# Recurrent mixer of a hybrid decoder layer: each tile's preparation and finish made in the middle of its neighbours

## The chip, the cores and the metric

The kernel runs on one NeuronCore of a Trainium2 chip. TensorE (PE in the profile, PEld for its weight loads) multiplies matrices, VectorE (DVE) and ScalarE (ACT) work on tiles in SBUF and PSUM, GpSimd (POOL) and SyncE (SP) mostly issue DMAs. Each engine runs its own instructions strictly in the order in which they were written, and waits for others on semaphores. The metric is the device time of one execution in microseconds; lower is better.

## The reference, cut to what matters

One layer of a hybrid decoder is applied to a prompt of 2048 tokens and to 8 samples of 8 new tokens. The changed part is the first quarter of the mixer, a recurrence with 4 heads of 64 channels (all in fp32):

```python
def _wkv7_step(S, inp):
    rt, wt, kt, vt, at, bt = inp
    sa = jnp.einsum('bhvk,bhk->bhv', S, at)
    S = S * wt[:, :, None, :] + sa[..., None] * bt[:, :, None, :] + vt[..., None] * kt[:, :, None, :]
    return S, jnp.einsum('bhvk,bhk->bhv', S, rt)

def rwkv7_mix(z_rw, shift0, wkv0, W, i):
    z_prev = jnp.concatenate([shift0.astype(dt)[:, None], z_rw[:, :-1]], axis=1)
    zs = z_rw + (z_prev - z_rw) * W['mu_shift'][i]              # shift
    r, k, v, xw, xa, xg = split_cols(zs, RWKV_SPLITS)
    w_log = -softplus(-(W['w0'][i] + tanh(xw) @ W['w_lora'][i])) - 0.5
    decay = exp(-exp(w_log))                                    # rates
    a = sigmoid(W['a0'][i] + xa @ W['a_lora'][i])
    g = sigmoid(xg) @ W['g_lora'][i]                            # gate
    kk = heads(k * W['k_k'][i]); kk = kk / max(norm(kk), 1e-12)
    k = k * (1.0 + (a - 1.0) * W['k_a'][i])
    S_T, y = lax.scan(_wkv7_step, wkv0, (r, decay, k, v, -kk, kk * a))
    yn = ((y - mean) * rsqrt(var + eps)) * W['lnx_g'][i] + W['lnx_b'][i]   # norm
    bonus = sum(r * k * W['r_k'][i]) * v
    return (yn + bonus) * g, S_T, z_rw[:, -1]
```

Beside it the layer has a causal convolution (31 taps), a sparse attention, an output projection, a gated feed-forward part and a gated input embedding (the last two share the stage `ffn_down`, where one line of the change lies).

## The kernel before

The stages run one after the other: `project_in`, `rwkv` (the mixer, and the prompt's convolution in TensorE's gaps), `conv_finish`, two attentions, `mix_out`, `ffn_up`, `ffn_down`. Inside `rwkv` the prompt is cut into 16 tiles of 128 tokens (two chunks of 64), then the 8 samples into 4 tiles of two samples. Every engine has one `body` that a hardware loop runs 16 times (`main`) and another loop 4 times (`samp`). A class `Steps` numbers what an engine has done: `at(name, i)` is a wait for step `name` of tile `i`, `prev(name, i)` for that of the tile before.

The order inside a tile is written by hand. First comes the front: VectorE makes the shifted inputs `zd`, `zs` from `zin` (L1634 to L1642), the raw keys and their squares; TensorE multiplies these (`kn`) and the low-rank rows (`lora`); ScalarE takes sigmoids, one square root (`rn`) and two exponentials (`pall`, `pinv`); VectorE makes `RA`, `Bc`, `Kc`. Then the middle: TensorE multiplies `Bc` with `RA` (step `L`, the first one that needs the front), and a chain of small products alternates between TensorE and the evacuations into `X`, `X2`, `XT`, `X2T` and the growing inverse `T`, up to `WU`, `R2`, `GT`, `Hs`. Then the state: for each chunk TensorE multiplies `GT` and `R2` with the state `ST`, and VectorE makes the next `St`, `ST` and, at the end, `y` (L1760). Last comes the tail: mean, variance, reciprocal, gain, bias, bonus and gate on `y` (L1763 and on), two transposes by TensorE (L1498) and the evacuation `rw_oT` by ScalarE, which a DMA stores. A recurrence binds a tile to the one before only through `ST`.

The convolution has 62 independent products a prompt tile (`conv(n)`, weights `cv_diag`); they are spread by hand over places where TensorE would wait: 10 before `kn`, 4 and 10 more before `L`, 25 between `L` and `Hs`, and the last 13 before the state. `L1330` is the helper line of nearly all these products, `L1532` that of ScalarE's, `L1622` that of VectorE's two-operand ones.

TensorE's body begins with these waits, so that a tile starts when the last one is finished:

```python
pe.wait_ge(*g["vec"].prev("out", i))
pe.wait_ge(*g["act"].prev("oT", i))
```

In `ffn_down`, VectorE waits for the gain of a norm (`fd_gain`, L1012) before it goes through the tiles, though only the last third of that stage uses it.

## Time and profile before

| | us |
|---|---|
| median of 3 runs (lowest, highest) | 6275.16 (6273.7, 6282.37) |
| the profiled execution, its own time | 6284.03 |
| its span, first to last instruction | 6282.4 |
| TensorE busy | 5030.4 (80%) |
| VectorE busy | 2545.0 (41%) |
| ScalarE busy | 1917.2 (31%) |
| granted TensorE clock, mean share of full | 0.829 |

The page cuts the span into 40 slices of 157 us. The mixer lies in slices 5 to 12; TensorE is busy there in 7 or 8 tenths of a slice, against 9 in the long products of the feed-forward stages. Matmuls are pipelined, so a busy TensorE need not be at its peak, and idle time of an engine that nobody waits for costs nothing.

### The profile page before, as it was taken

To read this page: it belongs to the slowest core of one execution; us is meant where nothing else is said; L and a number is where in the kernel's file an instruction comes from. 1 tells how busy PE (TensorE), PEld (TensorE's weight loads), DVE (VectorE), ACT (ScalarE), POOL (GpSimd) and SP (SyncE) were. 2 spreads that over 40 slices of the span, in tenths; PEclk is the share of its full clock that TensorE was granted. 3 is DMA by queue.
4 is the path that set the end of the run, shared out by engine and by line. 5 is a ranking of instruction groups with operands and counts; after the bars stand their busy time and mean duration, and the time that the engine had idled before them with its cause. 6 is when DMAs were issued, how large, how long until landed. Compare 5 with 4: busy or idle time off the path is not lost. (4 is left out here: it accounts for less than half of the span.)

```text
span 6282.4 us, 68904 instructions
## 1 busy us (share of the span) xinstructions
PE 5030.4 (80%) x25340; PEld 3786.2 (60%) x25340; DVE 2545.0 (41%) x5235; ACT 1917.2 (31%) x3177; POOL 306.3 (5%) x473
## 2 busy tenths in 40 slices
PE   8999478778765456677777627887999999899999
PEld 4445377677653234455555414576888888777877
DVE  1111155555444676677786164233222222212133
ACT  1000022222222466666576442323111111101033
POOL 0000300000000000000000100000000000000000
PEclk9999688898866555556678867898999999999999
DMA  3110300000001100000000202254121111244311
GB/s 125 55 43 34 44 8 11 11 8 11 8 5 31 50 13 12 11 9 10 3 5 4 100 0 87 89 186 136 42 54 41 41 41 41 97 148 147 113 69 63
DMA packets 316981, 314.79 MB, mean 50 GB/s; under 512 B 145115, under 2 KB 266425, under 8 KB 310409
## 3 DMA queue, kind: packets, MB, share of 16 engines
q1 hardware_dynamic: 286713, 175.80, 10.5%
q0 software_dynamic: 30096, 136.76, 6.0%
q8 instruction: 100, 1.64, 0.1%
q14 instruction: 72, 0.59, 0.0%
HBM read 211.29 MB, written 102.33 MB: 50 GB/s over the span
## 5 line engine op out<-in xcount | busy, mean ns | idle before, releaser
L616 PE MATMUL fu_ps<-fu_h_hi,fu_w_lo 128*128 128x512 f32 (+1 forms) x1760 | 655.8, 373 | 39.6 <-DVE fu_h_lo L673 31.8
L617 PE MATMUL fu_ps<-fu_h_lo,fu_w_hi 128*128 128x512 f32 (+1 forms) x1760 | 654.9, 372 | 0.0
L618 PE MATMUL fu_ps<-fu_h_hi,fu_w_hi 128*128 128x512 f32 (+1 forms) x1760 | 652.6, 371 | 0.0
L2323 PE MATMUL ap_ps<-ap_V,ap_PT 128*128 128x64 f32 x2176 | 418.4, 358 | 209.4 <-ACT ap_PT L2448 209.1
L2323 PEld LDWEIGHTS ap_ps<-ap_V,ap_PT 128*128 128x128 f32 x2176 | 385.2, 267 | 263.0 <-ACT ap_PT L2448 263.0
L856 PE MATMUL fd_ps<-fd_w_lo,fd_a_hi 128*128 128x512 f32 (+1 forms) x1088 | 428.4, 394 | 31.4 <-DVE fd_w_lo L987 18.2
L857 PE MATMUL fd_ps<-fd_w_hi,fd_a_lo 128*128 128x512 f32 (+1 forms) x1088 | 426.4, 392 | 0.0
L858 PE MATMUL fd_ps<-fd_w_hi,fd_a_hi 128*128 128x512 f32 (+1 forms) x1088 | 426.0, 392 | 0.0
L616 PEld LDWEIGHTS fu_ps<-fu_h_hi,fu_w_lo 128*128 128x128 f32 x1760 | 337.2, 192 | 99.8 <-issue 41.5
L618 PEld LDWEIGHTS fu_ps<-fu_h_hi,fu_w_hi 128*128 128x128 f32 x1760 | 337.3, 192 | 57.4
L617 PEld LDWEIGHTS fu_ps<-fu_h_lo,fu_w_hi 128*128 128x128 f32 x1760 | 337.4, 192 | 56.8
L248 PE MATMUL pi_psz<-pi_hT,pi_w 128*128 128x512 f32 (+1 forms) x880 | 341.0, 559 | 5.5 <-ACT pi_hT L213 5.5
L2344 PE MATMUL ap_ps<-ident,ap_lg 128*128 128x128 f32 x1088 | 228.0, 359 | 123.7 <-ACT ap_lg L2419 109.1
L2532 DVE TENSOR_SCALAR_CACHE_REDUCE ap_seen<-ap_sc,ap_srch 128x384 bf16<-128x384 f32 (+13 forms) x210 | 310.1, 1477 | 5.3
L2344 PEld LDWEIGHTS ap_ps<-ident,ap_lg 128*128 128x128 f32 x1088 | 177.6, 194 | 211.3 <-ACT ap_lg L2419 154.5
L1330 PE MATMUL rw_ps<-cv_up,cv_diag 128*128 x1984 | 288.0, 300 | 14.6 <-DVE rw_zd L1634 13.3
L2426 ACT ACTIVATE ap_sgn<-ap_sc,ap_srch 128x384 bf16<-128x384 f32 (+13 forms) x224 | 292.4, 1305 | 2.9
L1330 PEld LDWEIGHTS rw_ps<-cv_up,cv_diag 128*128 128x128 f32 x1984 | 267.6, 213 | 24.6 <-issue 20.7
L248 PEld LDWEIGHTS pi_psz<-pi_hT,pi_w 128*128 128x128 f32 x880 | 171.1, 219 | 172.9 <-issue 172.1
L649 ACT ACTIVATE fu_gpre<-fu_ps 128x512 f32<-128x512 f32 x88 | 52.5, 599 | 730.4 <-PE fu_ps L618 730.4
L254 PE MATMUL pi_psz<-pi_w,pi_hT 128*128 128x512 f32 (+3 forms) x816 | 265.0, 487 | 0.0
L687 DVE TENSOR_SCALAR fu_gate<-fu_gpre,fu_cw 128x2048 f32<-128x2048 f32 x22 | 29.6, 1347 | 545.5 <-ACT fu_gprs L649 493.8
(508 smaller groups left out, 8289.2 us busy)
## 6 DMA issues: line engine op xcount, KB each, us to landing
fd_x<-x SPq DMA_DIRECT2D x48, 512.0 KB, 4.7
aT<-fu_gate POOLq DMA_DIRECT2D x22, 1056.0 KB, 8.0
fu_w_raw<-in_ffn_up SPq DMA_DIRECT2D x44, 512.0 KB, 5.1
fd_a<-aT SPq DMA_DIRECT2D x32, 704.0 KB, 4.9
x<-fd_x POOLq DMA_DIRECT2D x32, 512.0 KB, 3.0
zT<-pi_zc POOLq DMA_DIRECT2D x44, 256.0 KB, 2.3
fd_w_raw<-in_ffn_down SPq DMA_DIRECT2D x10, 1024.0 KB, 11.9
za<-pi_za POOLq DMA_DIRECT2D x16, 546.0 KB, 3.1
```

Of the source, the lines that this page charges most:

```text
L248: mm = pe.matmul(psz[:, bank, 0:n_tok], w[:, k, c * P:(c + 1) * P], hT[:, k, 0:n_tok], start=(k == 0), stop=(k == KD - 1))
L616: pe.matmul(out, wl, hh, start=(k == 0), stop=False)
L617: pe.matmul(out, wh, hl, start=False, stop=False)
L618: mm = pe.matmul(out, wh, hh, start=False, stop=(k == KD - 1))
L856: pe.matmul(out, a_hi[:, s, k, 0:n], w_lo[:, k, cols], start=first, stop=False)
L857: pe.matmul(out, a_lo[:, s, k, 0:n], w_hi[:, k, cols], start=False, stop=False)
L858: return pe.matmul(out, a_hi[:, s, k, 0:n], w_hi[:, k, cols], start=False, stop=last)
L1330: return pe.matmul(out, lhsT, rhs, start=start, stop=stop, skip_group_check=True)
L2323: return pe.matmul(out, lhsT, rhs, start=start, stop=stop, skip_group_check=True)
L2344: mm = pe.transpose(pb[4 + b][:, x * P:(x + 1) * P], lg[:, h, k * P:(k + 1) * P], ident)
L2426: act.activation(sgn[:, 0:keys(g)], sc[:, g % 3, 0:keys(g)], ACT.Sign, bias=state[:, NCAND:NCAND + 1], accum_out=s2[:, 0:1]).then_inc(*act ...
L2532: dve.tensor_scalar(seen[:, 0:keys(i)], row, col(CAND), 0.0, ALU.is_ge, ALU.add, accum_out=got).then_inc(*vec_s.step(f"t{i}_{r}"))
```

## The change

All of it but one line is in `rwkv`. `Steps` is split: a new class `Stretches` keeps three counters an engine, for the front, the middle and the tail, so that their instructions may be interleaved in any order. The front of tile `i + 1` and the tail of tile `i - 1` become functions, called from the middle of tile `i`; a body takes `behind` and `ahead`, and the first and the last tile of each loop are written out apart, so the loops run over 14 and 2 tiles. The gate goes through two more buffers (`g_next`, `g_new`), the bonus product gets its own (`bv`, made in the middle). The state's multiplications no longer wait for the tail. The convolution's 62 products are spread anew: 32 before the state (36 in the last tile) and 30 behind it, where the last `decays` of the next tile are under way. SyncE loads two tiles ahead. In `ffn_down`, the wait for the gain moves from ahead of all tiles to just before its first use.

```diff
@@ ffn_down, VectorE
             a_low(uses[0])
             for n in range(len(pieces["A"])):
                 w_low("A", n)
-            dve.wait_ge(gain_ld, 16)
...
                     if q == "B":
+                        dve.wait_ge(gain_ld, 16)
                         norm(0)
@@ rwkv, SyncE
-            with sp.Fori(0, TILES - 1) as i:
-                at, after = sp.snap(i * P), sp.snap(i * P + P)
-                wait_loop(sp, passed, *main["vec"].at("zs", i))
+            sp.wait_ge(*main["vec"].at("zs", 0))
+            load(P)
+            sp.wait_ge(*main["vec"].at("zs", 1))
+            load(2 * P)
+            with sp.Fori(1, TILES - 2) as i:
+                at, after = sp.snap(i * P - P), sp.snap(i * P + 2 * P)
+                wait_loop(sp, passed, *main["vec"].at("zs", i + 1))
                 load(after)
-                wait_loop(sp, passed, *main["act"].at("oT", i))
+                wait_loop(sp, passed, *main["act"].at("oT", i - 1))
                 store(at)
@@ rwkv, TensorE
+            def keys_and_lora(g, j):
+                pe.wait_ge(*g["vec"].at("sqk", j))
+                pe.wait_ge(*g["act"].at("tanh", j))
+                mul(bank(7)[:, 256:512], headones[:, :], sqk[:, :, :].rearrange("p b t -> p (b t)")).then_inc(*s.step("kn"))
...
+            def decays(g, j):
+                pe.wait_ge(*g["vec"].at("lw", j))
+                pe.wait_ge(*g["vec"].prev("Sa1", j))
...
-                pe.wait_ge(*g["vec"].prev("out", i))
-                pe.wait_ge(*g["act"].prev("oT", i))
...
                 each("D4", 0, lambda out, h: mul(out, X[:, h, :], XT[:, h, :]))
-                conv(4)
+                if ahead:
+                    vec("bonus")
+                    keys_and_lora(g, i + 1)
+                else:
+                    conv(4)
...
                 act("WU")
+                if ahead:
+                    pe.wait_ge(*g["vec"].at("u", i + 1))
+                    pe.wait_ge(*g["act"].at("skk", i + 1))
...
-                mm = conv(CONV_B * CONV_W)
-                if mm is not None:
-                    mm.then_inc(*s.step("conv"))
+                if behind:
+                    act("y0")
+                    turn_out(g, i - 1)
+                conv(4)
...
-                vec("out")
-                for b in range(2):
-                    mm = pe.transpose(bank(3)[:, b * P:(b + 1) * P], ...)
-                mm.then_inc(*s.step("oT"))
+                if ahead:
+                    decays(g, i + 1)
+                mm = conv(CONV_B * CONV_W)
+                if mm is not None:
+                    mm.then_inc(*s.step("conv"))
...
-            with pe.Fori(0, TILES) as i:
-                body(main, i)
+            keys_and_lora(main, 0)
+            decays(main, 0)
+            body(main, 0, False, True)
+            with pe.Fori(1, TILES - 1) as i:
+                body(main, i, True, True)
+            body(main, TILES - 1, True, False)
+            turn_out(main, TILES - 1)
@@ rwkv, ScalarE: in the middle of tile i
                 pe("X4")
                 run(g, "X4", X[:, :, :], heads(2))
+                if ahead:
+                    low_rows(g, i + 1)
                 pe("T16")
                 run(g, "T16", X[:, :, :], heads(5))
+                if ahead:
+                    rates(g, i + 1)
                 pe("T32")
                 run(g, "T32", X2[:, :, :], heads(1))
+                if ahead:
+                    key_norms(g, i + 1)
+                if behind:
+                    deviation(g, i - 1)
+                if ahead:
+                    act.activation(warm[:, :], eps[:, :], ACT.Exp)
                 pe("WU")
@@ rwkv, VectorE: in the middle of tile i
+                if ahead:
+                    shift(g, i + 1)
                 pe("L")
...
+                if ahead:
+                    squares(g, i + 1)
                 pe("KT")
...
                 tt(g, "T6", T[1][:, :, :], heads(5), T[0][:, :, :], ALU.add)
+                if ahead:
+                    new_keys(g, i + 1)
+                    key_norms(g, i + 1)
+                if behind:
+                    gated(g, i - 1)
                 pe("R2")
...
+                if ahead:
+                    decayed(g, i + 1)
```

TensorE at the end of a prompt tile: `rw_GT` and `rw_R` with `rw_ST` are the state's products, `rw_y` the tail's transposes, `rw_lw` the next tile's decays. Before:

```order
L1464 REGISTER_ALU
L1330 MATMUL rw_ps<-rw_ST,rw_GT 64x64 x4
L1330 MATMUL rw_ps<-rw_ST,rw_R 64x64 x4
L1321 REGISTER_ALU
L1330 MATMUL rw_ps<-rw_ST,rw_GT 64x64 x4
L1330 MATMUL rw_ps<-rw_ST,rw_R 64x64 x4
L1321 REGISTER_ALU
L1498 MATMUL rw_ps<-ident,rw_y 128x128 x2
L1507 REGISTER_ALU
L1507 COMPARE_AND_BRANCH
```

and now:

```order
L1353 MATMUL rw_ps<-rw_ST,rw_GT 64x64 x4
L1353 MATMUL rw_ps<-rw_ST,rw_R 64x64 x4
L1381 REGISTER_ALU
L1353 MATMUL rw_ps<-rw_ST,rw_GT 64x64 x4
L1353 MATMUL rw_ps<-rw_ST,rw_R 64x64 x4
L1366 REGISTER_ALU
L1367 ISA
L1353 MATMUL rw_ps<-rw_tri,rw_lw 128x256 x2
L1353 ISA
L1353 MATMUL rw_ps<-cv_up,cv_diag 128x128
```

The transposes that waited for the tail have left this place; the decays of the next tile stand here, and 30 products of the convolution before the branch.

VectorE between the last `T` (step `T6`) and the evacuation of `R2`. Before:

```order
L1622 TENSOR_TENSOR rw_T<-rw_ps,rw_T 128x512
L1615 REGISTER_ALU
L1622 TENSOR_TENSOR rw_R<-rw_ps,rw_RA 128x256
L1615 REGISTER_ALU
L1740 COPY rw_GT<-rw_ps 128x2x64 x2
```

and now (the seven rows of `rw_y` up to `rw_R` come behind the last row shown):

```order
L1720 TENSOR_TENSOR rw_T<-rw_ps,rw_T 128x512
L1770 REGISTER_ALU
L1773 TENSOR_SCALAR rw_kt<-rw_a,rw_chp 128x128 x2
L1774 REGISTER_ALU
L1775 SCALAR_TENSOR_TENSOR rw_kt<-rw_kt,rw_zs 128x256
L1779 REGISTER_ALU
L1780 TENSOR_SCALAR rw_rn<-rw_rn 128x256
L1781 REGISTER_ALU
L1782 RECIPROCAL rw_rn<-rw_rn 128x256
L1820 ISA
L1821 RECIPROCAL rw_var<-rw_var 128x4
```

The next tile's keys and key norms and the last tile's norm and gate now stand ahead of `R2`, where nothing stood.

ScalarE between the evacuation of `T32` into `rw_X` and that of `WU`. Before:

```order
L1528 REGISTER_ALU
L1532 ACTIVATE rw_X<-rw_ps 128x512
L1528 REGISTER_ALU
L1532 ACTIVATE rw_WU<-rw_ps 128x512
L1528 REGISTER_ALU
```

and now:

```order
L1580 ACTIVATE rw_X<-rw_ps 128x512
L1604 REGISTER_ALU
L1605 REGISTER_ALU
L1580 ACT_TABLE_LOAD
L1580 ACTIVATE rw_rn<-rw_ps 128x256
L1620 ISA
L1580 ACTIVATE rw_var<-rw_var,rw_eps 128x4
L1650 ACT_TABLE_LOAD
L1650 ACTIVATE rw_warm<-rw_eps 128x1
L1629 REGISTER_ALU
L1580 ACTIVATE rw_WU<-rw_ps 128x512
```

Two square roots and the two table loads that they bring with them now stand between the two evacuations.

## Rows read from the trace of the kernel before

**Rows 1.** Windows: us, busy of PE, PEld, DVE, ACT, POOL, PEclk, DMA share, GB/s.

```profile
765.00:1709.00 944.00, 743.76 (x6408) 659.20 (x6408) 487.47 (x1128) 242.81 (x478) 0.00 (x0) 0.89 0.04 9
1709.00:1982.00 273.00, 169.24 (x1236) 137.43 (x1233) 114.00 (x285) 63.19 (x130) 16.89 (x27) 0.65 0.05 6
...
1292.00:1350.00 58.00, 44.41 (x400) 39.40 (x400) 31.02 (x73) 15.59 (x32) 0.00 (x0) 0.92 0.05 10
...
1350.00:1409.00 59.00, 49.01 (x400) 43.55 (x400) 29.42 (x68) 14.86 (x29) 0.00 (x0) 0.84 0.05 10
```

**Rows 2.** Waits between 765 and 1709 us: total, times, longest.

```profile
PE rw_ps L1498 <- DVE rw_y L1622: 98.3, 16, 6.1
...
PE rw_ps L1330 <- DVE rw_Bc L1622: 47.3, 16, 3.0
```

**Rows 3.** Timeline, first prompt tile: start, us, engine, line, names, idle before.

```profile
768.61 0.60 PE L1330 MATMUL rw_ps<-rw_sqk,rw_headones 128*128 128x256 f32 x2
...
771.02 1.16 PE L1330 MATMUL rw_ps<-cv_up,cv_diag 128*128 x8
...
779.26 0.71 PE L1330 MATMUL rw_ps<-rw_Bc,rw_RA 64*128 64x128 f32 x8 [2.96 <-DVE rw_Bc L1622]
...
814.31 0.29 DVE L1622 TENSOR_TENSOR rw_St<-rw_ps,rw_St 128x128 f32<-128x128 f32 x1 [0.39 <-PE rw_ps L1330]
...
820.55 0.69 PE L1498 MATMUL rw_ps<-ident,rw_y 128*128 128x128 f32 x2 [6.14 <-DVE rw_y L1622]
```

**Rows 4.** Timeline, a later prompt tile.

```profile
1592.80 4.58 PE L1330 MATMUL rw_ps<-cv_up,cv_diag 128*128 x20 [0.89 <-DVE rw_zd L1634]
...
1601.04 1.28 ACT L1532 ACT_TABLE_LOAD   x1
...
1601.55 1.13 PE L1330 MATMUL rw_ps<-rw_tri,rw_lw 128*128 128x256 f32 x4 [0.76 <-DVE rw_lw L1656]
...
1602.33 0.38 ACT L1532 ACTIVATE rw_rn<-rw_ps 128x256 f32<-128x256 f32 x1
...
1603.08 1.75 DVE L1660 RECIPROCAL rw_rn<-rw_rn 128x256 f32<-128x256 f32 x1
...
1607.87 1.22 PE L1330 MATMUL rw_ps<-rw_Bc,rw_RA 64*128 64x128 f32 x8 [2.96 <-DVE rw_Bc L1622]
...
1613.82 1.16 PE L1330 MATMUL rw_ps<-rw_X,rw_XT 128*128 128x128 f32 x8 [0.83 <-DVE rw_XT L1694]
...
1636.43 0.43 DVE L1622 TENSOR_TENSOR rw_R<-rw_ps,rw_RA 128x256 f32<-128x256 f32 x1 [2.68 <-PE rw_ps L1330]
...
1639.20 3.17 PE L1330 MATMUL rw_ps<-cv_up,cv_diag 128*128 x26
...
1642.30 0.38 PE L1330 MATMUL rw_ps<-rw_ST,rw_GT 64*64 64x64 f32 x5
```

**Rows 5.** Tile rw_oT: count, duration ns min/median/max, first and last start.

```profile
L1532 ACT ACTIVATE rw_oT<-rw_ps x20: 383/383/384, 821.4 to 1975.4; 128x256 f32<-128x256 f32 x20
```

**Rows 6.** Timeline, around and in the first sample tile.

```profile
1708.69 0.38 ACT L1532 ACTIVATE rw_oT<-rw_ps 128x256 f32<-128x256 f32 x1 [2.28 <-PE rw_ps L1498]
...
1730.09 1.23 PE L1330 MATMUL rw_ps<-rw_Bc,rw_RA 64*128 64x128 f32 x8 [4.25 <-DVE rw_Bc L1622]
...
1773.92 0.48 DVE L1760 TENSOR_TENSOR rw_y<-rw_ps,rw_y 128x128 f32<-128x128 f32 x2
```

**Rows 7.** Timeline, ffn_down: first tiles.

```profile
5491.28 1.38 ACT L930 ACTIVATE fd_a_hi<-fd_a 128x1408 fp32r<-128x1408 f32 x1 [2.18 <-DMA fd_a<-aT]
...
5507.98 1.62 DVE L993 TENSOR_TENSOR fd_a_lo<-fd_a,fd_a_hi 128x1408 fp32r<-128x1408 f32 x1 [16.37 <-DMA fd_gain<-in_ple_norm]
...
5509.66 0.79 PE L856 MATMUL fd_ps<-fd_w_lo,fd_a_hi 128*128 128x512 f32 x1 [12.41 <-DVE fd_a_lo L993]
...
5511.76 1.63 DVE L993 TENSOR_TENSOR fd_a_lo<-fd_a,fd_a_hi 128x1408 fp32r<-128x1408 f32 x1 [1.02 <-ACT fd_a_hi L930]
...
5527.82 1.38 ACT L930 ACTIVATE fd_a_hi<-fd_a 128x1408 fp32r<-128x1408 f32 x1 [16.09 <-PE fd_ps L858]
```

More of the change, by code:

```diff
@@ L85, in prev, with __init__, open, step @@
         return self.sem, i * n + value
+class Stretches:
+    def __init__(self, nc, name, **stretches):
+        self.all, self.of = [], {}
+        for k, names in stretches.items():
+            self.all.append(Steps(nc, None, f"{name}_{k}", names))
+            for step in names:
+                self.of[step] = self.all[-1]
+    def open(self, engine):
+        for steps in self.all:
+            steps.open(engine)
+    def step(self, name):
+        return self.of[name].step(name)
+    def at(self, name, i):
+        return self.of[name].at(name, i)
+    def prev(self, name, i):
+        return self.of[name].prev(name, i)
 def make_identity(nc, ident, made):
@@ new lines, in rwkv @@
+        VEC_MAIN = ["X", "XT", "T1", "O32", "O64", "X2T", "X4T", "T2", "QB", "X8", "T3", "KM", "T4", "AM0", "P1", "MV", "bonus", "T5", "P2", "T6",
+                    "R2", "G", "bv", "St0", "Sa0", "S0", "St1", "Sa1", "S1", "y"]
+        VEC_TAIL = ["mean", "yc", "yq", "var", "rstd", "yn", "yg", "yb", "yv", "out"]
+        PE_FRONT = ["kn", "lora", "lp"]
+        PE_MAIN = ["L", "BT", "tok", "X2", "X2T", "X4", "X4T", "D1", "X8", "D2", "KT", "D3", "T16", "P1", "MV", "bonus", "D4",
+                   "T32", "P2", "D5", "WU", "R2", "Y0", "G", "H", "S0", "Y0s", "S1", "Y1s"]
@@ L1378, in body @@
                 mm.then_inc(*s.step("tok"))
-                vec("rk")
-                act("g")
-                for b in range(2):
-                    mm = mul(bank(0)[:, 0:H], rk[:, b, :], rk_w[:, b, :], b == 0, b == 1)
-                mm.then_inc(*s.step("bonus"))
-                conv(3)
+                if not g["sample"]:
+                    pe.wait_ge(*g["act"].prev("conv", i))
+                    pe.sem_inc(pe_passed, 1)
+                conv(2)
                 act("tok")
-                vec("bonus")
                 vec("XT")
@@ L1416, in body @@
                 mm.then_inc(*s.step("MV"))
+                vec("rk")
+                for b in range(2):
+                    mm = mul(bank(6)[:, 256:256 + H], rk[:, b, :], rk_w[:, b, :], b == 0, b == 1)
+                mm.then_inc(*s.step("bonus"))
                 act("T16")
@@ L1462, in body @@
                 act("H")
-                if not g["sample"]:
-                    pe.wait_ge(*g["vec"].prev("S1", i))
                 for c in range(2):
@@ L1614, in body @@
+            def body(g, i, behind, ahead):
                 s = g["vec"]
@@ L1741, in body @@
                 op.then_inc(*s.step("G"))
+                after("bonus")
+                tt(g, "bv", bv[:, :, :], tok[:, 3, :].rearrange("p (h v) -> p h v", h=H), bonus[:, :].unsqueeze(2).to_broadcast([P, H, C]), ALU.mult)
                 act("H")
@@ L1778, in body @@
[L1778 to L1788 removed]
+                if ahead:
+                    decayed(g, i + 1)
@@ new lines, in front @@
+            def front(g, j):
+                shift(g, j)
+                shifted(g, j)
+                squares(g, j)
+                log_decays(g, j)
+                masked_decays(g, j)
+                new_keys(g, j)
+                key_norms(g, j)
+                normed_keys(g, j)
+                decayed(g, j)
+            front(main, 0)
+            body(main, 0, False, True)
+            with dve.Fori(1, TILES - 1) as i:
+                body(main, i, True, True)
+            body(main, TILES - 1, True, False)
@@ L1792, in _ @@
             dve.wait_ge(zcl, 1)
-            with dve.Fori(0, S_TILES) as i:
-                body(samp, i)
+            front(samp, 0)
+            body(samp, 0, False, True)
+            with dve.Fori(1, S_TILES - 1) as i:
+                body(samp, i, True, True)
+            body(samp, S_TILES - 1, True, False)
+            centred(samp, S_TILES - 1)
+            variance(samp, S_TILES - 1)
+            gated(samp, S_TILES - 1)
 CONV_W, CONV_B = 31, 2
```

472 lines of the change are left out of this document (271 added, 201 removed).

## The prediction

> **What bounds the kernel now.** I read the page's slices first, then windows by stage, then the waits of the mixer, then its timeline tile by tile. The mixer's tiles take 944 us for the prompt and 273 us for the samples, of 6282.4 us [rows 1]. In the prompt TensorE is busy for 743.76 of the 944 us, VectorE for 487, ScalarE for 243: no engine is full, so a chain bounds it. The waits name it: TensorE stands still 6.1 us a tile until the gated `y` is there, and 3.0 us a tile until `Bc` is [rows 2]. Both are places where it waits for a front or a tail, and most of the rest of front and tail is filled with convolution products, which it must do anyway, so their time comes back only if they can fill something else. It can: the next tile's front needs nothing of this tile, and the tail is needed by no other tile.
>
> **A prompt tile now.** 944 / 16 = 59.0 us. **A prompt tile then.** With the tail off TensorE's path and the front made ahead, a tile is the path from `L` to `L`. From `L` to the last sum into the state (`Sa1`) the first tile shows 814.31 - 779.26 = 35.05 us, at full clock [rows 3]. The edits between these two points:
> - 32 convolution products instead of 38. Thirteen (x26) took 3.10 us, from 1639.20 to the state's first product at 1642.30 [rows 4], 0.238 us each: -1.4 us. Where they filled a wait they save nothing, so 0 is the other end.
> - the next tile's key and low-rank products between `D4` and `T32`: 771.02 - 768.61 = +2.4 us [rows 3].
> - two transposes of the last tile's `y` behind `Hs`: +0.7 us [rows 3].
> - `X2` waits today for VectorE's `XT`, 0.83 us [rows 4]. `shift` of the tile after next now stands on VectorE ahead of `X`, but behind the last tile's `rk`, under the 30 convolution products; so it is over before `L`. `X2` then goes by ScalarE's evacuation of `tok`: -0.8 us. Without the cover it would be up to 2.4 us later (four 448-column operations).
> - `squares` on VectorE ahead of `KM` and `T4`: three small operations, +0.9 us, of which some falls into TensorE's two extra products there: I count +0.6.
> - VectorE between `T6` and `R2`: keys, key norms, norm and gate of three tiles' work. The reciprocal is 1.75 us, the others are nine operations of at most 0.43 us, in all 5.5 us. VectorE idles 2.68 us ahead of `R2` today [rows 4], so `R2` comes 2.8 us later, and two more operations (0.8 us) stand before `GT`. But the state, which needs both, began 5.9 us after that `R2` row, behind 13 products (3.1 us). Now it stands behind the transposes and 4 products. `GT` is ready about 4.5 us after the old `R2` time, TensorE at about 4.2: +0.3 us.
> - ScalarE before `WU`: table load 1.28, root 0.38, a second root, second load 1.28, a dummy: about 3.5 us, of which load and root have rows [rows 4]. TensorE needs `D5`, VectorE's `T6` and `WU`'s products for some 3.3 us of that: +0.2 us.
>
> The sum is 35.05 - 1.4 + 2.4 + 0.7 - 0.8 + 0.6 + 0.3 + 0.2 = 37.1 us. The small terms were added as if each stood alone; several fall into one another's waits (the later `X2` row waits 0.83 us, the key products cover the wait for `T5`). Credited fully they leave 35.4 us. I take 36.0. From `Sa1` to the next `L`: VectorE's sum 0.3, decays 0.95 (the step from 1601.55 to the convolution products behind them, by its 1.13), 30 products at 0.222 to 0.238, 6.7 to 7.1 us. Under these, two exponentials (1 us) and three VectorE operations of the `R2` row's size (1.3 us) make `A` and `B` in 2.5 us, so `L` does not wait: 36.0 + 0.3 + 0.95 + 6.8 = 44.0 us a tile (42.7 to 45.3).
>
> **Both ends of the prompt.** The first `L` stood at 779.26 us, behind 10 products that now come later (2.4 us) [rows 3]. With a slower clock after a bare front I take 778. The last tile: `L` to the transposes took 41.3 us in the first tile [rows 3]; now 26 products stand ahead of ScalarE's root, and the bonus is made earlier: 44.5. So the last transposes are at 778 + 15 x 44.0 + 44.5 = 1482.5, their evacuation at 1483.3 against 1708.69 [rows 6]: **225 us** less.
>
> **Sample tiles.** Four took 1975.4 - 1708.69 = 266.7 us [rows 5, 6]. The first `L` comes 21.4 us behind the prompt's last evacuation, now 20.6 (`rk` no longer ahead of `A`). `L` to `y` is 43.8 us [rows 6]. These tiles have no convolution to take out, so the additions count: `squares` +1.0, bonus products +0.4, keys and low-rank +1.3 net of the wait they fill, transposes +0.7, `X2` -0.7, ScalarE +0.2: 46.7. Behind `y`: state out 1.3, decays 1 to 2, exponentials 1, `A`, `B` 1.2: 5. A tile is 51.5 us (48 to 55); 3 x 51.5 + a last one of 50 + 20.6 = 225 us: **42 us** less.
>
> **ffn_down.** VectorE stood 16.37 us at the gain, though ScalarE had its input ready at 5491.28 + 1.38; TensorE stood 12.41 us for the result [rows 7]. Without it the second product starts 12.4 us sooner. The third tile's low half was ready at 5511.76 + 1.63 = 5513.4 by its own DMA, and the second product, 17.9 us long today with a slow start, would end at 5515 or a little sooner [rows 7]. So the gain is not given back at once: 12.4 to 14, I take **13 us**. The gain's DMA stays where it is; it is not needed before the last third of the stage.
>
> **The sum.** The profiled execution took 6284.0 us, of which 6282.4 in its span; 6284 - 225 - 42 - 13 = 6004. The median of the runs is 8.9 us below the profiled one, so I predict **5995 us**.
>
> **A rule weighed: table loads.** In the row, the root starts at 1602.33, directly behind the load's 1.28 us; nothing is paid beside [rows 4]. The Trainium skill (ScalarE: Activation LUTs, What ACT_TABLE_LOAD costs) states a drain of about 1.38 us on top of each load, 2.66 us a switch. By the row, two loads between `T32` and `WU` are hidden; by the rule they are not, see the first rival.
>
> **A rule weighed: loop ends.** TensorE idles 0.89 us at the top of a tile, until VectorE's `zd` by the profile [rows 4], so a refill of instructions there costs at most about that; it now lies behind 30 queued products, and I charge nothing (14 x 0.9 = 13 us at most). The Trainium skill (Runtime: NRT & Kernel Launch, Instruction fetch mechanics) states that a taken branch to code outside the current window must fetch it first. No row shows such a stall apart.
>
> **Rivals.**
> 1. *ScalarE in the middle decides.* If two loads cost 2.8 us more a tile ahead of `WU`, as an idle of that size before `WU` would show: 18 tiles have it, +50 us, 6045 us. For it: `WU` has only 0.2 us to spare. Against: the row of the root. The Trainium skill's drain would be this case. Chance 0.10.
> 2. *The clock stays uneven.* Tiles differ today by clock alone: two windows of 400 products each have TensorE busy 44.41 and 49.01 us at a clock of 0.92 and 0.84 [rows 1]. The slow products follow the long waits: 20 took 4.58 us behind the tail, against 2.4 for as many at full speed; behind the 0.83 us wait eight took 1.16 us, full speed [rows 4]. The new tile has no wait above 1.1 us, so I forecast 2.4 GHz throughout. If one stretch a tile still falls to 1.2 GHz, 2 to 3 us each: 16 x 2.5 = +40 us, 6035 us. Chance 0.10.
> 3. *Better.* The added pieces fall wholly into waits (42.7 us a tile), and the samples gain a higher clock too (47 a tile): 5995 - 20 - 14 = 5960 us. Chance 0.15.
> 4. *Slower: code.* 20 bodies, each begun by a jump or new code, on engines that now depend on each other in mid-tile. If each start waited as long as the longest landing in the rows, about 16 us (VectorE's 16.37 for a DMA), 20 x 16.4 = 328 us would eat all 280: 6323 us. It decides from 14 us a tile on. Against: the top of a tile costs at most 0.9 us today. Chance 0.03.
>
> **How the numbers follow.** The forecast, within 20 us, has 0.62. The range takes in rivals 1 to 3: 5955 to 6045. About 0.2% is what a measurement of this kernel tells from no change; only rival 4 and an unseen stall of its kind lie above, so faster 0.96, same 0.01, slower 0.03.
>
> **What would show it.** Windows of 44 us a prompt tile with TensorE busy over 40 and the clock near 1; no wait of TensorE for `rw_y` or `rw_Bc` above 0.5 us; in the tile, waits at `X2` and `T16` of up to 1 us; sample tiles of 51 us; in `ffn_down` no VectorE wait for `fd_gain` and TensorE's second product 12 us nearer to the first. Wrong would be: idle TensorE before `WU` is evacuated or before the state (rival 1, or VectorE's 5.5 us), a clock under 0.95 in the prompt (rival 2), gaps at the head of every body (rival 4).

## The result, and the profile after

The changed kernel takes **5947.26 us** (median of 4 runs, 5936.63 to 5953.48) against 6277.53 us (4 runs, 6273.7 to 6282.37) for the kernel before: a ratio of 0.9472, 95% interval [0.9455, 0.9488], 330 us less. The prediction said 5995 us, 5955 to 6045. The direction was right and the size 48 us short, 8 us below the range. The profiled execution took 5945.43 us, span 5943.8. Everything below is read from that and from the experiments' own profiles.

Three windows of the changed kernel: the prompt tiles, the sample tiles, and one prompt tile from `L` to `L`. Columns: us, then busy us and instructions of PE, PEld, DVE, ACT, POOL, then granted clock, DMA share, GB/s.

```profile
765.00:1455.00 690.00, 652.21 (x6408) 598.62 (x6408) 472.49 (x1128) 233.17 (x513) 0.00 (x0) 0.99 0.06 13
1455.00:1658.00 203.00, 138.17 (x1232) 113.93 (x1232) 110.75 (x285) 62.53 (x138) 15.29 (x24) 0.79 0.07 8
1242.50:1284.69 42.19, 40.42 (x402) 37.22 (x402) 29.69 (x71) 14.51 (x32) 0.00 (x0) 1.00 0.06 14
```

Against [rows 1]: the prompt took 944 us with TensorE busy for 79%; now it takes 690 with TensorE busy for 95%. A steady tile is 42.19 us, with TensorE at full clock and busy for 40.42 of them. The clock accounts for a good part: the same 6408 instructions were 743.76 us of busy time at a clock of 0.89, and are 652.21 at 0.99.

The four largest of TensorE's waits left in the prompt (line waited for: us in total, times, longest):

```profile
PE rw_ps L1353 <- DVE rw_O L1848: 11.3, 14, 0.8
PE rw_ps L1353 <- DVE rw_ST L1720: 10.9, 16, 0.7
PE rw_ps L1353 <- DVE rw_Bc L1720: 3.9, 1, 3.9
PE rw_ps L1375 <- DVE rw_y L1720: 3.4, 1, 3.4
```

The two waits of [rows 2], 98.3 and 47.3 us, are down to one of 3.4 (the last tile's `y`) and one of 3.9 (the first tile's `Bc`). Two small ones stay in nearly every tile, ahead of `X2` and between the halves of the state. Here is the same steady tile on TensorE, from `L` on (all products go by line 1353, a helper's; 1463 and 1375 are transposes):

```profile
1242.50 0.71 PE L1353 MATMUL rw_ps<-rw_Bc,rw_RA 64*128 64x128 f32 x8
...
1246.36 1.15 PE L1353 MATMUL rw_ps<-rw_X,rw_XT 128*128 128x128 f32 x8 [0.81 <-DVE rw_O L1848]
...
1261.52 0.63 PE L1353 MATMUL rw_ps<-rw_sqk,rw_headones 128*128 128x256 f32 x2
1262.08 0.48 PE L1353 MATMUL rw_ps<-rw_lora,rw_low 32*128 32x256 f32 x1
1262.09 0.48 PE L1353 MATMUL rw_ps<-rw_low,rw_lora 32*128 32x128 f32 x2
...
1262.72 0.70 PE L1353 MATMUL rw_ps<-rw_lora,rw_low 64*128 64x256 f32 x2
1263.35 0.66 PE L1463 MATMUL rw_ps<-ident,rw_T 128*128 128x128 f32 x4
...
1273.34 0.44 PE L1375 MATMUL rw_ps<-ident,rw_y 128*128 128x128 f32 x2
1273.61 1.06 PE L1353 MATMUL rw_ps<-cv_up,cv_diag 128*128 x8
...
1276.09 0.27 PE L1353 MATMUL rw_ps<-rw_ST,rw_GT 64*64 64x64 f32 x2 [0.69 <-DVE rw_ST L1720]
```

The next tile's key and low-rank products take 1263.35 - 1261.52 = 1.83 us, the transposes of the last tile's `y` 0.27 us. ScalarE's and VectorE's added work shows in no idle time of TensorE. The wait ahead of `X2` is put down to VectorE's `rw_O`, but `X2` doesn't wait for that step: `XT` was ready at 1244.89, and `X2` starts right behind ScalarE's evacuation of `tok` (1245.63 + 0.59), as the prediction had it. ScalarE in the same tile, with its two table loads ahead of `WU`:

```profile
1265.24 1.28 ACT L1580 ACT_TABLE_LOAD   x1
1266.54 0.38 ACT L1580 ACTIVATE rw_rn<-rw_ps 128x256 f32<-128x256 f32 x1
1266.82 0.29 ACT L1580 ACTIVATE rw_var<-rw_var,rw_eps 128x4 f32<-128x4 f32 x1
1267.12 1.28 ACT L1650 ACT_TABLE_LOAD   x1
1268.41 0.20 ACT L1650 ACTIVATE rw_warm<-rw_eps 128x1 f32<-128x1 f32 x1
1269.05 0.60 ACT L1580 ACTIVATE rw_WU<-rw_ps 128x512 f32<-128x512 f32 x1 [0.43 <-PE rw_ps L1353]
```

It is done 0.43 us before `WU`'s products are. The first sample tile, `L` and the first product of its state:

```profile
1474.86 1.23 PE L1353 MATMUL rw_ps<-rw_Bc,rw_RA 64*128 64x128 f32 x8 [3.85 <-DVE rw_Bc L1720]
...
1510.53 0.35 PE L1353 MATMUL rw_ps<-rw_ST,rw_GT 64*64 64x64 f32 x5 [0.46 <-ACT rw_ST L1580]
```

That is 35.7 us, where before it was 38.3 (from 1730.09 [rows 6] to 1768.41), though the tile now holds the next one's front as well. In `ffn_down` the gain's wait is gone, and another has come up behind it:

```profile
5163.77 1.63 DVE L1016 TENSOR_TENSOR fd_a_lo<-fd_a,fd_a_hi 128x1408 fp32r<-128x1408 f32 x1 [1.09 <-ACT fd_a_hi L953]
...
5184.03 1.38 ACT L953 ACTIVATE fd_a_hi<-fd_a 128x1408 fp32r<-128x1408 f32 x1 [20.29 <-DMA fd_a<-aT]
```

Where [rows 7] had 16.37 us of waiting there are 1.09. But the third tile's input landed only at 5184.03; its low half was ready at 5185.44 + 1.62 = 5187.06, and TensorE waited 2.9 us for it.

**Where the 338.6 us of the span went.** The prompt's last evacuation came at 1454.34 against 1708.69: 254.4 us. The last sample one came at 1657.2 against 1975.4, so the samples gave 318.2 - 254.4 = 63.8. `ffn_down`, from its first `fd_a_hi`, took 799.2 against 809.8 us: 10.6. That is 328.8. The other 9.8 came from stages that weren't changed, nearly all from `ffn_up` (TensorE's first to last product 1104.5 against 1114.2 us).

### The profile page after: what moved, and what is told of

It reads as the page before. It is cut to its first block and busy times, and to the rows that moved or that the text cites. A ratio compares the mean times of both kernels' runs of the same rounds, so it can differ in the third digit from the quotient of the medians.

```text
span 5943.8 us, 68433 instructions
## 1 busy us (share of the span) xinstructions
PE 4890.8 (82%) x25340; PEld 3691.2 (62%) x25340; DVE 2526.8 (43%) x5235; ACT 1904.2 (32%) x3217; POOL 305.0 (5%) x473
## 5 line engine op out<-in xcount | busy, mean ns | idle before, releaser
L1353 PE MATMUL rw_ps<-cv_up,cv_diag 128*128 (+1 forms) x1984 | 245.5, 276 | 0.0
L879 PEld LDWEIGHTS fd_ps<-fd_w_lo,fd_a_hi 128*128 128x128 f32 (+1 forms) x1088 | 202.5, 186 | 68.1 <-issue 18.1
```

What stands on the lines that cost most here:

```text
L879: pe.matmul(out, a_hi[:, s, k, 0:n], w_lo[:, k, cols], start=first, stop=False)
```

## The experiments

Each is compared with runs of the kernel before on the same chip; "against the changed kernel" is the difference of two such ratios, times 6277 us. By their intervals such a difference is known to about 13 us (15 to 17 in experiments 9 to 11); a smaller one rests on the tiles in the trace, and not on the time of the whole. Tile times are read from the evacuations of `oT`.

**1. The gain's wait alone.** The kernel before, with one edit:

```
-            dve.wait_ge(gain_ld, 16)
             for u in uses:
...
                     if q == "B":
+                        dve.wait_ge(gain_ld, 16)
                         norm(0)
```

> The kernel before with the third part of the change alone: VectorE's wait for the gain of the last norm moved from ahead of the first tile of ffn_down to ahead of its first use. Theory (the wait is worth what it cost in that stage, and nothing else): 10 to 13 us less than the kernel before, ffn_down's first two tiles 11 us shorter, and the stage ahead of it, ffn_up, as long as in the kernel before (its last product at 1136 us from its first weight load). Rival (the 9.7 us that ffn_up also lost in the changed kernel come with the change): ffn_up near 1127 us here as well. Rival (given back later): under 5 us in the whole.

Ratio 0.9984 [0.9974, 0.9994], 6258.24 against 6273.55 us. By the ratio that is 10 us (4 to 16); the two medians lie 15 apart. `ffn_down` took 799.7 us in place of 809.8: 10.1. The change's third part is worth that, and the theory holds for it. For `ffn_up` it failed, and so did its rival: TensorE's first to last product took 1097.1 us here, 17 less than in the profile of before, with not a line of the stage or of anything ahead of it changed. In the profiles of the twelve experiments, none of which touches the stage, it took 1093.0 to 1109.5 us. So `ffn_up`'s 9.7 us are scatter between executions, and the profile of before was a long one there. They are not part of the change.

**2. The front no longer ahead.**

```
-                if ahead:                      # between D4 and T32
+                if ahead and g["sample"]:
                     vec("bonus")
                     keys_and_lora(g, i + 1)
...
+                if ahead and not g["sample"]:  # behind the state
+                    conv(10)
+                    vec("y")
+                    keys_and_lora(g, i + 1)
+                    conv(4)
                 if ahead:
                     decays(g, i + 1)
```

and so on VectorE (`front(g, i + 1)` behind `y`) and ScalarE.

> The changed kernel with the front of a prompt tile no longer made ahead: its shift, rates, keys and decays come behind the state of the tile before it, among the last 26 convolution products, as they did; norm and gate still in the middle of the next tile; sample tiles unchanged. Theory (front and tail were two separate stretches, and each gave its own wait back): from the last sum into the state to L it is again about 15 us, as in the kernel before, in place of 8.1, less the key products (1.8) and more of the 4 convolution products in the middle: 49 us a prompt tile, 5947 + 15 x 7 = 6050 us. Rival (once the tail is out of the way the front hides under the convolution products wherever it stands): under 44 us a tile, below 5980. Rival (only both together help): 55 us or more a tile, above 6130.

Ratio 0.9637 [0.9622, 0.9652], 104 us more than the changed kernel. Its tiles:

```profile
1297.20:1347.14 49.94, 43.61 (x402) 39.41 (x402) 30.55 (x71) 17.30 (x37) 0.00 (x0) 0.93 0.05 12
1347.14:1396.36 49.22, 43.84 (x402) 39.83 (x402) 30.54 (x71) 17.40 (x36) 0.00 (x0) 0.93 0.05 12
```

As the theory said: 59.0 us before, 49.6 with the tail moved alone, 42.19 with both. In this order the tail gave 9.4 us a tile and the front 7.4 (the front moved alone was not run), and the clock over the whole prompt went 0.89, 0.93, 0.99 on the way.

**3. The tail at its own end.** Norm, gate and transposes of `y` in their own tile, under the 30 convolution products, the front ahead as in the changed kernel.

```
                     mm.then_inc(*s.step("conv"))
+                if not g["sample"]:
+                    turn_out(g, i)
...
                 op.then_inc(*s.step("y"))
+                if not g["sample"]:
+                    centred(g, i)
+                    variance(g, i)
                 if ahead:
                     decayed(g, i + 1)
+                if not g["sample"]:
+                    gated(g, i)
```

> The changed kernel with norm, gate and transposes of y of a prompt tile at its own end: VectorE makes them behind y, in part behind the products A, B and K of the next tile, ScalarE's root between the exponentials and the next sigmoid, TensorE's two transposes behind the last 30 convolution products. Sample tiles unchanged. Theory (the tile is set by TensorE's own products, and 6.8 us of convolution products are long enough to cover the tail as well, if A and B don't wait for all of it): L waits by at most 1 to 2 us for B, since mean and variance (1.7 us) now stand ahead of it; 42.2 to 44 us a tile, 5947 to 5975. Rival (the tail must lie in the middle of a tile, where VectorE idles): the transposes wait for the gate, 3 us or more a tile, 5995 us or more.

Ratio 0.9455 [0.944, 0.9469], 11 us less than the changed kernel, which the intervals don't tell from nothing; in the trace the prompt ends 9 us sooner, gained at its two ends. The tile is the same to a hundredth:

```profile
1238.01:1280.19 42.18, 40.51 (x404) 37.20 (x404) 30.09 (x72) 15.80 (x34) 0.00 (x0) 1.00 0.07 14
```

Some 5 us of VectorE's work went from the middle of a tile to its end and nothing moved. The middle was no better place than the end; what mattered was that TensorE no longer stands still for the tail. This is what a tile looks like that is set by TensorE's own products.

**4. The order of the low-rank products.**

```
                 mul(bank(7)[:, 0:256], low[0:32, :], lora[0:32, :])
+                mul(bank(5)[:, 0:256], low[64:128, :], lora[64:128, :])
                 for b in range(2):
-                    mul(...)      # rows 32 to 63
-                mul(bank(5)[:, 0:256], low[64:128, :], lora[64:128, :]).then_inc(*s.step("lora"))
+                    mm = mul(...)
+                mm.then_inc(*s.step("lora"))
```

> The changed kernel with the low-rank products of the next tile issued as the kernel before had them: that of rows 0 to 31, that of rows 64 to 127, then the two of rows 32 to 63 (the change had put the one of rows 64 to 127 last). Theory (of two small products in a row that use different rows of TensorE the second starts with the first, and the other order lost it): the group takes 2.4 us from its first to the next product in place of 1.83, and as TensorE's own work sets the tile, 0.5 us a prompt tile and about as much a sample tile: 9 to 11 us more than the changed kernel, 5957. Rival (the 1.83 us come from something else, such as a wait that is gone): no difference, under 3 us.

Ratio 0.9488 [0.9475, 0.9501], 10 us more, as expected, though no more than the intervals allow for nothing; the tile is the evidence. The group takes 1222.98 - 1220.54 = 2.44 us and the tile 42.80:

```profile
1220.54 0.63 PE L1353 MATMUL rw_ps<-rw_sqk,rw_headones 128*128 128x256 f32 x2
1221.10 1.32 PE L1353 MATMUL rw_ps<-rw_lora,rw_low 32*128 32x256 f32 x4
1222.35 0.71 PE L1353 MATMUL rw_ps<-rw_low,rw_lora 32*128 32x128 f32 x4
1222.98 0.66 PE L1464 MATMUL rw_ps<-ident,rw_T 128*128 128x128 f32 x4
```

and its weight loads:

```profile
1221.10 0.29 PEld L1353 LDWEIGHTS rw_ps<-rw_lora,rw_low 32*128 32x128 f32 x2 [0.33 <-issue]
1221.72 0.29 PEld L1353 LDWEIGHTS rw_ps<-rw_lora,rw_low 64*128 64x128 f32 x2 [0.33 <-issue]
```

In the changed kernel the product of rows 0 to 31 and the first of rows 32 to 63 start 0.01 us apart (1262.08 and 1262.09). Here, with the one of rows 64 to 127 between them, they don't. The theory's wider words, that any two products on different rows do, are not borne out: those of rows 0 to 31 and 64 to 127 stand next to each other here, and their weights are loaded 0.62 us apart. Why one pair does and the other doesn't is open. The 0.61 us saved came off the tile whole. In the samples the trace shows more than the edit can explain: 217.4 us at a clock of 0.72, in place of 202.9 at 0.79 (see the samples below).

**5. Two more table loads.**

```
                     act.activation(warm[:, :], eps[:, :], ACT.Exp)
+                    act.activation(warm2[:, 0:1], eps[:, :], ACT.Sqrt)
+                    act.activation(warm2[:, 1:2], eps[:, :], ACT.Exp)
```

> The changed kernel with two more table loads and two more one-column activations on ScalarE in the middle of each tile, between the root of the variance and the evacuation of WU: 2 x (1.28 + 0.20) = 3.0 us. In the changed kernel's profile ScalarE idles 0.43 us there. Theory (ScalarE has 0.43 us to spare and no more, and TensorE has nothing in its queue but 4 convolution products): TensorE waits 2.3 to 2.6 us for WU, in 18 tiles: 41 to 47 us more than the changed kernel, 5988 to 5994. Rival (ScalarE is well ahead, the loads are hidden): no difference, below 5955. A third load of the same kind that also drained the engine for over a us would give 5 us a tile, 6040.

Ratio 0.9599 [0.9584, 0.9614], 80 us more: nearly twice the theory. ScalarE and TensorE in one tile, and the granted clock behind the wait:

```profile
1230.86 1.28 ACT L1652 ACT_TABLE_LOAD   x1
1232.16 0.20 ACT L1652 ACTIVATE rw_warm<-rw_eps 128x1 f32<-128x1 f32 x1
1232.37 1.28 ACT L1653 ACT_TABLE_LOAD   x1
```

```profile
1234.57 0.66 PE L1354 MATMUL rw_ps<-rw_QB,rw_WU 128*64 128x128 f32 x8 [2.43 <-ACT rw_WU L1581]
...
1240.03 1.91 PE L1354 MATMUL rw_ps<-cv_up,cv_diag 128*128 x8
```

```profile
1234.00:1240.00 6.00, 5.43 (x74) 5.03 (x75) 3.07 (x9) 1.05 (x4) 0.00 (x0) 0.67 0.00 0
1240.00:1246.00 6.00, 5.36 (x53) 4.73 (x52) 2.15 (x8) 1.67 (x5) 0.00 (x0) 0.76 0.08 22
1246.00:1252.00 6.00, 6.00 (x55) 5.95 (x54) 4.00 (x9) 1.92 (x4) 0.00 (x0) 1.00 0.00 0
```

The wait is 2.43 us, as expected (2.3 to 2.6). But TensorE then runs in part at its lower clock: four convolution products take 1.91 us in place of 1.06. The tiles are 47.3 us on average, 5.1 more: 2.4 of wait, and 2.7 behind it, where the clock is low. The time alone would also fit the third case named above, a load that drains the engine (5 us a tile, 6040; the run took 6035.87). The rows rule it out: the wait has the length of the loads, and nothing stands behind a load. A load costs 1.28 us and the next activation starts 0.02 us behind it, even with three loads in a row. The Trainium skill (ScalarE: Activation LUTs, What ACT_TABLE_LOAD costs) states a drain of about 1.38 us on top of each; no row here shows one.

**6. More work on VectorE in the middle.**

```
                 if behind:
+                    dve.reciprocal(yq[:, :, :], mean_big[:, :, :])
                     gated(g, i - 1)
```

> The changed kernel with one more reciprocal of 128x256 on VectorE (1.75 us) in the middle of a tile, ahead of norm and gate of the tile before, its result unused. The prediction had counted 0.3 us a tile for VectorE's 5.5 us of work there. Theory (VectorE is within 0.3 us of setting the transposes of y and the state, and TensorE has only 4 convolution products behind): 1.3 to 1.7 us a tile in 18 tiles: 23 to 31 us more than the changed kernel, 5970 to 5978. Rival (TensorE's own products set the tile and VectorE has over 1.7 us to spare there): under 5955.

Ratio 0.952 [0.9505, 0.9535], 30 us more. TensorE waits 1.16 us for the gated `y` in each tile, and then 0.47 us more ahead of the state, for what VectorE makes behind `R2`:

```profile
1250.69 0.44 PE L1377 MATMUL rw_ps<-ident,rw_y 128*128 128x128 f32 x2 [1.16 <-DVE rw_y L1722]
...
1252.49 0.35 PE L1355 MATMUL rw_ps<-rw_ST,rw_GT 64*64 64x64 f32 x5 [0.47 <-DVE rw_bv L1722]
```

Two tiles of three take 43.80 us at full clock, 1.61 more than in the changed kernel. So of the 1.75 us added VectorE had 0.14 to spare: the theory held, and VectorE is all but a second bound of the tile. In the third tile the clock falls as well:

```profile
1207.44:1251.24 43.80, 40.48 (x402) 37.21 (x402) 31.30 (x73) 14.53 (x32) 0.00 (x0) 1.00 0.06 14
1251.24:1296.69 45.45, 42.13 (x402) 38.73 (x402) 31.31 (x73) 14.52 (x33) 0.00 (x0) 0.96 0.06 13
```

**7. The last waits filled.**

```
-                conv(2)
+                conv(6)
                 act("tok")
...
                     elif c == 1:
+                        conv(3)
                         vec("S0")
```

> The changed kernel with 7 of the last 30 convolution products of a prompt tile put into the two places where TensorE still waits in the profile: 4 more ahead of X2 (0.81 us waited) and 3 between the two halves of the state (0.69 us). Sample tiles unchanged. Theory (TensorE's own work sets the tile, so any wait that is filled comes back): 1.3 to 1.5 us a tile, 40.7 to 40.9 us, 20 us less than the changed kernel: 5927. Rival (the chain from A and B through the state to the next A and B sets it): the same tile, 42.2, since what is filled ahead lengthens the wait behind.

Ratio 0.9432 [0.9418, 0.9445], 25 us less. The tile is 40.73 us, and TensorE is busy for 40.45 of it:

```profile
1215.84:1256.57 40.73, 40.45 (x402) 37.25 (x402) 29.69 (x72) 14.51 (x33) 0.00 (x0) 1.00 0.07 15
```

The theory held: filling 1.5 us of waits gave 1.46. TensorE's own work bounds the prompt tile, and 0.28 us of it are left idle.

**8. Products added to the sample tiles.**

```
-                taps = iter(() if g["sample"] else [(b, j) ...])
+                taps = iter([(b, j) ...])
```

> The changed kernel whose four sample tiles also make 62 convolution products each, at the same places as a prompt tile, with their sums left in an unused bank (work added, nothing taken away). 248 products, at full clock 0.222 us each: 55 us. Theory (the sample tiles wait for VectorE and ScalarE, and their products run slowly since they stand still so often; filled, they run at full clock): 43 to 46 us a sample tile in place of 46 and 44, the granted clock above 0.95 there in place of 0.79, the whole within 10 us of the changed kernel, 5937 to 5957. Rival (the added products cost what they last): 40 us or more on top, above 5987.

Ratio 0.9475 [0.9459, 0.949], no difference in the whole. Within the samples the theory was half right. One sample tile:

```profile
1551.40:1601.70 50.30, 45.75 (x434) 41.65 (x433) 27.42 (x72) 14.88 (x35) 3.86 (x6) 0.90 0.07 7
```

The clock rose, to 0.90 and not above 0.95, and 13.8 us of products added 4 to 5 us to a tile of the changed kernel's trace and not 13.8. The tiles did not get as short as I expected.

**9. Convolution products moved from four prompt tiles to the four sample tiles.**

```
-            with pe.Fori(1, TILES - 1) as i:
-                body(main, i, True, True)
-            body(main, TILES - 1, True, False)
+            with pe.Fori(1, NOW) as i:            # NOW = TILES - S_TILES
+                body(main, i, True, True, i)
+            with pe.Fori(NOW, TILES - 1) as i:
+                body(main, i, True, True, None)   # no convolution here
+            body(main, TILES - 1, True, False, None)
```

> The changed kernel with the 62 convolution products of each of the last four prompt tiles made in the four sample tiles instead, at the same places there; no work is added or left out. Theory (in a prompt tile the convolution products lie almost wholly in waits, so taking them out saves little, and the waits they leave bare bring the slow clock: the sample tiles, which are prompt tiles without them plus the states in and out, took 46.1 and 44.2 us): 40 to 43 us a prompt tile without them in place of 42.2, 49 to 50 us a sample tile with them (as in the run with fillers), 5 to 20 us more than the changed kernel. Rival (TensorE's own work sets the prompt tile, so 13.8 us of it less make the tile at least 8 us shorter): 10 to 20 us less than the changed kernel.

Ratio 0.948 [0.9459, 0.9501], 5 us more, with the changed kernel's interval overlapping. A prompt tile without convolution products and a sample tile with them:

```profile
1315.07:1355.03 39.96, 29.43 (x276) 24.54 (x276) 29.42 (x72) 13.88 (x31) 0.00 (x0) 0.91 0.07 15
...
1546.46:1595.49 49.03, 44.49 (x434) 40.44 (x434) 27.34 (x72) 15.50 (x37) 3.86 (x6) 0.93 0.07 8
```

13.8 us of TensorE's work taken out shorten a prompt tile by 2.2 us, at a clock of 0.91. What is left is a chain through all three engines, TensorE's 29.43 us in it partly at the low clock; how long it is at full clock is not shown. As it runs, the two limits lie 2 us apart, and the work was not made to pay by moving it. (The tiles that kept their products were 0.36 us longer, 42.55, with two more waits of 0.2 us for VectorE in them; I have no cause for that.)

**10 to 12. Towards a faster version.** First the edits of 3 and 7 together:

> The changed kernel with two of the earlier edits together: norm and gate of a prompt tile at its own end, and 7 convolution products in the two places where TensorE still waited. Theory (the first gave 14 us by the shorter ends of the prompt, the second 20 to 25 by a shorter tile, and they don't touch each other, since VectorE and ScalarE have time to spare in the last third of a tile): 40.7 us a prompt tile, 32 to 38 us less than the changed kernel, a ratio to the kernel before of 0.941 to 0.942. Rival (with 7 fewer products behind the state the tail is no longer covered, L waits): 42 us a tile, no better than the tail at its own end alone.

Ratio 0.9457 [0.9437, 0.9476], about 9 us less than the changed kernel, in place of 32 to 38: the rival came closer. The tile is 41.61 us. With 7 products less behind the state the transposes wait 0.44 us for the gate, and `L` waits for them. Then the same with the prompt's end and the samples' start joined:

```
+                load_sample(0)
+                load_state(0)
                 sp.wait_ge(*main["act"].at("oT", TILES - 1))
                 store((TILES - 1) * P)
...
+            keys_and_lora(samp, 0)
...
             turn_out(main, TILES - 1)
             decays(samp, 0)
...
             act.wait_ge(wkv_st, 32)          # now behind decays(samp, 0)
```

> As the run of both edits together, with prompt and samples joined as well: the input of the first sample tile is loaded ahead of the store of the last prompt tile, its keys and low-rank products come ahead of the last prompt tile's transposes, and ScalarE waits for the prompt's state to be stored behind the sample's front, not ahead of it. In the changed kernel 20.5 us pass from the last prompt evacuation to the first sample L, of which TensorE stands still 9.1 us for ScalarE's rows. Theory (that gap is a chain over a DMA and two waits for stores, none of them needed): the first sample L 10 to 15 us earlier than in the run of both, a ratio of 0.939 to 0.940. Rival (the gap moves into the sample's first tile, since its state must be loaded as well): under 4 us.

Ratio 0.9432 [0.9414, 0.9449], in place of 0.939 to 0.940. From the last prompt `y` to the first sample `L` passed 20.3 us in place of 26.5: 6 us and not 10 to 15, neither the theory nor its rival. ScalarE's rows come 9 us earlier, but TensorE then stands 6.8 us for the last tile's gated `y`, which VectorE now makes behind the sample's keys, and the sample's decays stand behind those transposes. And last the joined start with the fill alone:

> The fill of the two waits (7 convolution products put ahead of X2 and between the halves of the state) with the joined start of the samples, norm and gate in the middle of the next tile as in the changed kernel. Tail and fill together had given 41.6 us a prompt tile, the fill alone 40.7, since with 7 products less behind the state the transposes at a tile's own end came 0.87 us late. Theory (the two edits that don't touch each other add up): 40.7 us a prompt tile, the first sample L 12 to 16 us behind the last prompt y, 5 to 12 us less than the fill alone, a ratio of 0.940 to 0.943 to the kernel before, the fastest of all. Rival (the last tile's norm and gate, now behind the sample's keys, give back what the joined start brings): no less than the fill alone, 0.943 or more.

Ratio **0.9422** [0.9409, 0.9434], 5909.73 against 6269.54 us: the lowest of all, 31 us below the changed kernel. From `y` to `L` here:

```profile
1416.26 0.48 DVE L1963 TENSOR_TENSOR rw_y<-rw_ps,rw_y 128x128 f32<-128x128 f32 x2
...
1439.57 1.22 PE L1364 MATMUL rw_ps<-rw_Bc,rw_RA 64*128 64x128 f32 x8 [2.48 <-DVE rw_Bc L1737]
```

23.3 us, against 29.1 with the fill alone: less, but not the 12 to 16 that were expected, with the same wait of 6.8 us for the gated `y`. The rival named its cause and had its size wrong. Against the fill alone (0.9432) it is within the intervals; by the traces the mixer ends 11 us earlier, of which the joined start explains 6.

## Why the prediction was short

The sum, by its own steps, against the profile (predicted, measured):

| step | predicted | measured | difference |
|---|---|---|---|
| first `L` | 778 | 777.03 | -1.0 |
| 15 tiles from `L` to `L` | 660.0 | 634.2 | -25.8 |
| last tile, `L` to evacuation | 45.3 | 43.1 | -2.2 |
| samples | 225 | 202.9 | -22.1 |
| `ffn_down` | -13 | -10.6 | +2.4 |
| other stages | 0 | -9.8 | -9.8 |

- **What bounds, and the mechanism: right.** Both waits went, the front and tail filled in as described, the windows show TensorE over 40 us busy a tile and the clock near 1. Experiments 2 and 3 show it part by part.
- **The term that failed, prompt: the additions between `L` and `Sa1`.** I had 35.05 -> 36.0 us, and 37.05 with each piece in full. Measured is 1276.58 - 1242.50 = 34.08. The rest of the tile, from `Sa1` to the next `L`, was 8.11 against 8.05 predicted. The step failed where it charged the small pieces. Keys and low-rank products: 2.4 charged, 1.83 measured; the 2.4 were read from a row with another order of the products, and the change's own order was in its diff (experiment 4). Transposes: 0.7 charged, 0.27 measured; the 0.69 of [rows 3] was the length of a row at a clock of 0.50, and not the step to the next product. `squares` 0.6, VectorE 0.3, ScalarE 0.2: charged 1.1 in all, nothing measured. The 36.0 that I took is what the sum gives without these 1.1. It was 1.9 us too much: 0.6 for the keys, 0.4 for the transposes, and 0.5 for a wait that the first tile's 35.05 held and the sum kept: `X4` stood 0.37 us for `X2T`, ahead of which VectorE made `QB`; the change puts `QB` behind it, and `X2` to `X4` takes 2.83 us in place of 3.31. The last 0.4 us are not traced to a row.
- **Why they cost nothing.** They were charged as if a chain through VectorE and ScalarE set the tile. With the tail and front filled in TensorE's own work sets it: work that it does not do itself is free up to a margin, and each of its own products counts whole (4 and 7). The margins are small: 0.43 us on ScalarE and 0.14 on VectorE (experiments 5 and 6), so VectorE's 0.3 was escaped by little. I had seen that the pieces fall into one another's waits, and put the fully credited sum at 35.4, without showing how it comes about; even that was 1.3 high. Behind it stands a comparison I did not make: TensorE's own work, 40.4 us a tile, against the tile forecast of 44.0. (40.4 is measured in the changed kernel; busy time times granted clock, 44.41 x 0.92 from [rows 1], would have given an estimate of 41.) It left some 3 us for waits, and I could name no more than 1.5 of them.
- **The samples: a tile of 51.5 us charged, 46.1 and 44.2 measured.** `L` to `y` was built up from the first sample tile at the clock it had, by adding pieces (0.65 over all samples [rows 1], 0.77 from `L` to the state). In those tiles TensorE stood still for up to 4.9 us at `y` and 4.2 at `Bc`. With these filled or shortened the clock was 0.79 and 0.87, and `L` to the state 35.7 us in place of 38.3 though work was added. That the waits held the clock down is supported by experiment 8 (0.90 with the waits filled), not shown for each. How far the samples come out is less certain than the prompt: in the profiles of experiments 2, 3 and 7, whose sample tiles are the same, they took 206.0, 209.7 and 204.3 us, and 217.4 in that of experiment 4, with the clock at 0.78, 0.76, 0.78 and 0.72. The 202.9 of the table is the shortest of them; all lie below the 225 predicted. One cause served for both stages: I forecast the clock of the prompt up to 1 and left the samples' where it was.
- **`ffn_down`: nearly right.** I held that the third tile's input lands in time. It came 39.5 us behind the stage's first `fd_a_hi`, against 37.8 before, and TensorE stood 2.9 us for it; 10.6 in the profile and 10 by experiment 1.
- **The 9.8 us elsewhere** belong to no step: the profiled execution of before was longer in `ffn_up` than any other here. They are not part of the 48 us either: the prediction took off 8.9 us for a profile above the median. The other lines of the table make 48.7. By runs the change is worth 330 us, not 338.6.
- **Rival 1 (ScalarE decides): no**, by a margin of 0.43 us. Its price of 50 us was too low: nearly the same cost, put in by hand, gave 80, since its waits bring the clock down. **Rival 2 (uneven clock): no**, 0.99. **Rival 3 (better): yes, and beyond its price.** It had 42.7 us a tile and 47 a sample tile, 5960 in all, with a chance of 0.15; the runs gave 42.2, 46.1 and 44.2, and 5947. **Rival 4 (code): no**; no gap stands at the head of a body, in either loop.
- **The two rules weighed** came out as the rows had it: no drain, no stall at a loop's end that TensorE waits for.

## What to carry to other kernels

When a change fills the waits of an engine, compare the forecast with that engine's own busy time at full clock: if little is left between the two, the engine becomes the bound, and what is added on the others costs nothing until their margin is used up. Measure that margin before relying on it: here it was 0.14 us on VectorE. A wait of 2.43 us on TensorE cost 5.1 us here, because the products behind it ran slower; so filling such waits pays twice (the two waits of [rows 2] were 145.6 us together, and the prompt lost 254), and a forecast must move the clock in every stage that loses waits. The cost of moved code is read with the order it will have, not the one it had.

## What the runs showed of the hardware

- **A wait and the clock.** 2.43 us of standing still: a granted clock of 0.67 and 0.76 in the two stretches of 6 us from about its end on, and 2.7 us lost beside the wait (experiment 5). 1.16 us, and 0.47 more a little later: full clock in two tiles of three (experiment 6). 0.81 and 0.69 us a tile: full clock throughout.
- **Two small products on different rows can start together.** Rows 0 to 31 and rows 32 to 63, next to each other in the queue: 0.01 us apart, 0.61 us less for the group. Rows 0 to 31 and rows 64 to 127, next to each other: 0.62 us apart, no gain (experiment 4). The Trainium skill (TensorE: Matmul & The Clock Gate, Part 3: Packing small matmuls — row/col tiling) has the rule: small products run side by side if their operands lie in different strips of 32 rows. The first pair agrees with it; the second, on different strips as well, did not run side by side.
- **Moving 13.8 us of work out of a tile shortened it by 2.2 us** and left the clock at 0.91 (experiment 9), while taking out 1.5 us of waits shortened it by 1.46 at full clock (experiment 7).
